# Moving the usual branch outcome to the front, two score chains, fillers in the first waits, late weights last

## The chip, the cores and the metric

The kernel runs on one core of a Trainium2 chip. The metric is device time in microseconds (us): the median of a few executions. A core has five engines with instruction streams of their own, which meet only through semaphores: TensorE (PE, matrix products into PSUM; PEld is its weight load), VectorE (DVE), ScalarE (ACT), GpSimd (POOL) and SyncE (SP), which here starts nearly all DMA transfers. Sixteen DMA engines serve all queues.

## The reference

Two layers over 272 positions (16 learned meta tokens and 256 frames) of width 1024, all float32. Layer 0 mixes tokens by latent attention with 16 heads, layer 1 by gated linear attention; each is followed by a mixture of 32 experts in 4 groups, of which every token uses two of one group.

```python
for i in range(DEPTH):                       # DEPTH = 2
    hn = rms_norm(h, norm_mix[i])
    h = h + (mla_mixer(hn, ...) if i % 2 == 0 else gla_mixer(hn, ...))
    h = h + hier_moe(rms_norm(h, norm_ffn[i]), w_rg[i], b_rg[i], w_re[i], b_re[i], w_gate[i], w_up[i], w_down[i])
return h[:, N_META:N_META + S]

def hier_moe(t, w_rg, b_rg, w_re, b_re, w_gate, w_up, w_down):
    g_logits = t @ w_rg + b_rg                               # 4 groups
    g_sel = argmax(g_logits); p_g = softmax(g_logits)[g_sel]
    e_logits = (t @ w_re + b_re).reshape(-1, 4, 8)[g_sel]     # 8 experts of that group
    top_p, top_i = top_k(softmax(e_logits), 2)
    gates = one_hot(experts) * top_p / sum(top_p) * p_g
    out = 0
    for e in range(32):                                      # D_EXPERT = 256
        hid = silu(t @ w_gate[e]) * (t @ w_up[e])
        out = out + gates[:, e:e + 1] * (hid @ w_down[e])
    return out
```

## The kernel before, in words

The stages follow one another: `norm(0)` and `mla()` (latent attention), the output product `mixer_out(0, ...)` with the routing of layer 0 woven in, `moe(0)`, then `second_layer()`, that is `norm(2)`, `gla()` with `mixer_out(1, ...)`, and `moe(1)`. The order of each engine's instructions is written out by hand.

**First stage.** PE starts with seven products on zeroed memory (L1377), turns the two frame tiles and the meta tokens as each arrives (`norm`, `turn`, L704 to L715; ident is the identity matrix that arrives with the first transfer), and multiplies by the first weights (L856) once DVE has written the turned rows and the weights have landed, in two halves of 20 products.

**Routing.** In `mixer_out` (L728) PE interleaves the output products of the second frame tile (L725) with the routing of the earlier tiles: the scores of 36 columns (4 groups and 32 experts) by eight products that accumulate over the width (`logits`, L834), copied from PSUM by ACT (L1530 to L1533), turned back to tokens by `logits_turned` (L770, product L774), and read by DVE's `route` (L1903), a chain of some twenty small operations. Each engine works in order: DVE's last residual addition (L1713) stands behind the route. The last tile's scores come later, token by token (L783). Then the first group of rows is gathered (L819).

**Expert layer.** The experts go in 8 groups of 4; each group has three parts of 4 MB (gate and up in two, down in one), 24 parts a layer, each of two halves. SP (`experts`, L532) issues the parts into a ring of 12 halves as PE's reads (`FAST.read`) free them; all go through one queue in the order of issue. Between parts 11 and 12 of layer 0 it also issues the router weights of layer 1 and the small weights `late` of the linear attention (L544 to L546). They are awaited through `in_moe` (at least 48) by the low-rank product of `gla` and by the routing of layer 1. Behind the last part come the weights of the linear attention (L579 on).

**The branch.** Each expert serves at most 32 tokens in the usual pass. If one has more, a flag is set (L2078), and PE, DVE, ACT and SP take a branch with further rounds. With these inputs no expert has more. On PE the flag is read before the first group (L1205); after the first four groups, PE takes one of two blocks (L1228 to L1236): both hold the late groups (`late_groups`) and `then`, which for layer 0 is the whole second layer. So PE's program contains the second layer twice, and the branch of layer 1 lies inside that of layer 0. `unread` (L1024) are identity products whose results nobody reads.

**The end.** SP stores the output in six transfers as DVE completes it, waits for them, and all five engines meet in a closing barrier (L122).

Of the kernel before, what the change touches and what calls it, by code (L numbers as in the profile page):

```python
# [26 lines left out]
P = 128  # L27
# [37 lines left out]
ROUTER = (KD + 1) * (NG + NE)  # L65
LATE = KD * QUAD + GH + GDV // P
BY_TOKEN = 192


def constants():  # L70
# [55 lines left out]
def build(nc, a, out, ctx):  # L126
# [237 lines left out]
    HT0 = [sum(NORM_TILES[:i]) + sum(MORE_TURNS[:i]) for i in range(5)]  # L364
    IN_MOE = [16, 48]
    START = 7
    N_ROWS = 2 * MASK_ROWS

    wz = ring[:, 0:KD * (ZA + ZB)].rearrange("p (k n) -> p k n", k=KD)
# [125 lines left out]
    def _(sp):  # L495
# [36 lines left out]
        def experts(l, first):  # L532

            for halves, wait in first:
                sp.wait_ge(*wait)
                for q in halves:
                    if len(halves) > 1 and not split(l, q // 2):
                        if q % 2 == 0:
                            load_part(l, q // 2)
                    else:  # L540
                        load_half(l, q)
            done = sum(len(halves) for halves, _ in first)
            for p in range(done // 2, PARTS):
                if (l, p) == (0, PARTS // 2):  # L544
                    sp.dma_start(router[:, :], a["late"][:, ROUTER:2 * ROUTER]).then_inc(in_moe, 16)
                    sp.dma_start(late, a["late"][:, 2 * ROUTER:]).then_inc(in_moe, 16)  # L546
                if split(l, p):
                    for q in (2 * p, 2 * p + 1):
                        if q == NHALF:
                            for c in range(2):  # L550
                                if c == 0:
                                    sp.wait_ge(z1_or_chunk, 17 + l)
                                else:
                                    sp.wait_ge(FAST.read, read_by(l, 0))
                                o = c * HALF // 2
                                sp.dma_start(HALVES[place(l, q)][:, o:o + HALF // 2],
                                             source(l, p // 3, p % 3)[:, o:o + HALF // 2]).then_inc(landing(l, p)[0], 16)
                        elif q >= done:
                            sp.wait_ge(FAST.read, read_by(l, q - NHALF))
                            load_half(l, q)  # L560
                else:
                    sp.wait_ge(FAST.read, read_by(l, 2 * p + 1 - NHALF))
                    load_part(l, p)
            with sp.If(overflow(sp, l)):
                K = OVER[l]
                sp.wait_ge(FAST.read, read_by(l, 2 * PARTS - 1))
                with sp.Fori(0, ROUNDS) as r:
                    with sp.Fori(0, GROUPS) as g:
                        for t in range(3):
                            sp.dma_start(SLOT[t], source(l, g, t)).then_inc(over_landed[l][t], 16)  # L570
                        sp.wait_ge(K.read, 6 * GROUPS * r + 6 * g + 6)
                        sp.sem_inc(K.seen, 1)
                sp.wait_ge(moe_done, l + 1)
# [119 lines left out]
    def _(pe):  # L693
        def norm(n):

            if n == 2:
                for b in range(2):
                    for i in range(2):
                        pe.wait_ge(*((FAST.add, LAST_ADD[0] + i + 1) if b == 0 else H_DONE[n][i]))
                        turn(i, range(HK * b, HK * (b + 1)))  # L700
                pe.wait_ge(*H_DONE[n][2])
                turn(2)
                return
            for i in ORDER[n]:  # L704
                pe.wait_ge(*H_DONE[n][i])
                turn(i)

        def turn(i, ks=range(KD)):
            if i == 2:
# [18 lines left out]
        def mixer_out(l, w, ahead=None):  # L728
# [3 lines left out]
            for i in range(2):  # L732
                for b in range(2):
                    if ahead:
                        ahead(i, b)
                    for k in range(KD):
                        if (l, i, b) == (0, 0, 0) and k < HK:
                            continue
                        if (l, i, b, k) == (0, 0, 1, 0):
                            pe.wait_ge(meta_squared, 1)  # L740
                            quads_summed(7, 0).then_inc(quad_done, 1)
                        if (i, b, k) == (1, 0, 2):
                            for t in ORDER[n][:-1]:
                                pe.wait_ge(*H_DONE[n][t])
                                turn(t)
                        if (i, b, k) == (1, 0, 6):
                            pe.wait_ge(hT_ok, HT0[n] + NORM_TILES[n] - 1)
                            pe.wait_ge(in_moe, IN_MOE[l])
                            logits(l, 5, COL[2] if NT[l] == 3 else META, COL[1])
                        if (i, b, k) == (1, 1, 2):  # L750
                            pe.wait_ge(lg_copied, 2 * l + 1)
                            pe.wait_ge(*HALF_ADDED[l])
                            logits_turned(ORDER[n][:-1])
                        mm = out_product(l, w, i, b, k)
                    mm.then_inc(out_done, 1)

# [10 lines left out]
            early_gathered(l)  # L767
            unread(4, BUSY[l])

        def logits_turned(tiles):  # L770

            for i in tiles:
                o = COL[1] if i == 2 else COL[i]
                mm = pe.transpose(ps[:, 6, (NG + NE) * i:(NG + NE) * (i + 1)], lgT[0:NG + NE, o:o + P], ident[0:NG + NE, 0:NG + NE])  # L774
            mm.then_inc(lg_turned, 1)

        def logits_by_token(l, i, ks):
# [56 lines left out]
        def logits(l, bank, c0, c1):  # L834

            for k in range(KD):
                mm = pe.matmul(ps[0:NG + NE, bank, 0:c1 - c0], wr[:, k, :], hT[:, k, c0:c1],
                               start=k == 0, stop=k == KD - 1)
            mm.then_inc(lg_done, 1)

        def meta_product(bank, src, ks, w, width):
# [187 lines left out]
        def moe(l, then=None):  # L1029
# [191 lines left out]
            def rounds():  # L1221
# [3 lines left out]
                        spilled(OVER[l], n, n + r + 1)  # L1225
                settled(pe, l)

            with pe.If(spills != 0):  # L1228
                late_groups(False)
                rounds()  # L1230
                if then:
                    then()
            with pe.If(spills == 0):
                late_groups(True)
                if then:
                    then()  # L1236

# [146 lines left out]
    def _(act):  # L1384
# [134 lines left out]
        def moe(l):  # L1519
# [8 lines left out]
            for i in ORDER[n]:  # L1528
                if i == 1:
                    act.wait_ge(lg_done, l + 1)  # L1530
                    if l == 0:
                        act.copy(lgT[0:NG + NE, COL[1]:POS].rearrange("p (j t) -> p j t", j=4), over(ps[0:NG + NE, 5, 0:QUAD], 4))
                    act.copy(lgT[0:NG + NE, META:COL[1]], ps[0:NG + NE, 5, META - c0:COL[1] - c0]).then_inc(lg_copied, 1)  # L1533
                    for b, done in ((0, HALF_ADDED[l]), (1, H_DONE[n][1])):
                        act.wait_ge(*done)
                        act.wait_ge(ffn_squared, rstd_count(n, 0))
# [139 lines left out]
    def _(dve):  # L1676
# [226 lines left out]
        def route(l, V):  # L1903
# [1 line left out]
            tiles = range(3)[V]  # L1905
            nt = len(tiles)
            first = c("first")
            dve.wait_ge(lg_turned, 2 * l + 1)
            W = NG + NE
            dve.wait_ge(rstd_ok, rstd_count(2 * l + 1, 0))  # L1910
            for i in tiles:
# [27 lines left out]
        def route_last(l):  # L1939
# [9 lines left out]
                link(STT(out, values, most_, order, ALU.is_equal, ALU.mult))  # L1949
                link(dve.tensor_reduce(place_, out, AX.X, ALU.max))  # L1950

            dve.wait_ge(lg_turned, 2 * l + 2)
            dve.wait_ge(rstd_ok, rstd_count(2 * l + 1, 1))
            link(STT(L[:, 1, :], ps[:, 6, BY_TOKEN:BY_TOKEN + NG + NE], rstd[:, 1:2], rb, ALU.mult, ALU.add))
            link(dve.tensor_reduce(best, lg, AX.X, ALU.max))
# [353 lines left out]
```

## Time and profile before

| | us |
|---|---|
| median of 3 runs | 679.11 (678.63 to 681.05) |
| span of the profiled execution, first to last instruction | 678.52 |
| PE busy | 630.3 (93%) |
| DVE busy | 231.4 (34%) |
| ACT busy | 128.5 (19%) |
| POOL busy | 50.9 (8%) |
| DMA queue of the data: 233.0 MB | 81.8% of 16 engines |

The profiled execution's span is 0.59 us below the median of the timed runs; what lies around it is taken as that. A busy PE is not a PE at its peak: matmuls are pipelined, and their shown durations overlap. "Granted clock" is the share of 2.4 GHz that TensorE was given; it has two levels here, 1.0 and 0.5. A float32 product is two instructions. "Idle before" names what ended an engine's wait; "issue" is a wait for nothing that the profile shows.

### The profile page before, as it was taken

The numbers are of one execution on the slowest core, as the hardware profiler recorded it, in microseconds if no ns is written. First come the engines' busy times: TensorE is split into PE (matmuls) and PEld (weight loads), VectorE is DVE, ScalarE is ACT, GpSimd is POOL, SyncE is SP. The second block draws the span as 40 slices with busy tenths as digits, with TensorE's granted clock in tenths as the row PEclk, the third lists the DMA queues.
The fourth block names the chain that finished last, engine by engine and source line by source line (L and its number), as shares of the span: only waits on it lengthen the run. The fifth ranks groups of instructions, "written<-read, shape, count | busy, mean of one in ns | idle before, by whom it ended". The sixth has DMA issues, their size and how long they took to land.

```text
span 678.5 us, 9528 instructions
## 1 busy us (share of the span) xinstructions
PE 630.3 (93%) x4125; PEld 342.0 (50%) x4125; DVE 231.4 (34%) x486; ACT 128.5 (19%) x284; POOL 50.9 (8%) x73
## 2 busy tenths in 40 slices
PE   7999999999999997999899999999999998688677
PEld 6744876455445445345368645654644442323323
DVE  2136864145221120121055996431721121201102
ACT  2145763111010000100023323221221000000001
POOL 1134100000000000000030710010000000000000
PEclk8999999999999996999999999999999999979789
DMA  9910492949999999999992416979899999999996
GB/s 354 380 46 1 190 426 84 422 183 379 427 431 431 437 431 424 429 427 424 427 437 93 185 63 258 394 309 433 345 411 443 426 428 428 426 430 433 432 418 245
DMA packets 12831, 233.89 MB, mean 345 GB/s; under 512 B 1648, under 2 KB 3184, under 8 KB 3952
## 3 DMA queue, kind: packets, MB, share of 16 engines
q1 hardware_dynamic: 12368, 233.02, 81.8%
q8 instruction: 37, 0.61, 0.4%
q10 hardware_dynamic: 416, 0.18, 0.1%
q14 instruction: 10, 0.08, 0.0%
HBM read 232.15 MB, written 1.05 MB: 344 GB/s over the span
## 4 chain that ended last, share of the span: by engine, by line
PE 79%; DMA 15%; another core or an unknown queue 2%; ACT 1%; issue 1%; DVE 1%; SPq 0%; DVEq 0%
PE ps L1069 14%; PE ps L725 8%; PE ps L819 8%; PE ps L1293 7%; DMA mem<-in_experts 7%; DMA rows<-in_experts 7%; PE ps L1084 6%; PE ps L1110 6%; PE ps L906 4%; PE ps L1281 4%; PE ps L856 3%; PE ps L811 2%; PE ps L846 1%; DMA mem<-in_mla_w_in 1%
## 5 line engine op out<-in xcount | busy, mean ns | idle before, releaser
L1069 PE MATMUL ps<-mem,hT 128*32 128x512 f32 x896 | 107.9, 625 | 16.7 <-DMA mem<-in_experts 16.5
L2038 DVE TENSOR_TENSOR mem<-mem,ps 128x256 f32<-128x256 f32 x16 | 9.7, 608 | 181.1 <-ACT mem L1552 181.1
L1069 PEld LDWEIGHTS ps<-mem,hT 128*32 128x32 f32 x896 | 28.4, 114 | 81.0 <-issue 58.9
L819 PE MATMUL ps<-mem,rows 128*128 128x128 f32 x480 | 63.2, 290 | 5.3 <-issue 4.9
L819 PEld LDWEIGHTS ps<-mem,rows 128*128 128x128 f32 x480 | 58.6, 201 | 13.0 <-issue 10.7
L725 PE MATMUL ps<-mem,hT 128*128 128x512 f32 x128 | 57.5, 598 | 0.0
L1110 PE MATMUL ps<-hT,mem 128*128 128x512 f32 x120 | 55.7, 606 | 0.3
L1084 PE MATMUL ps<-mem 128*32 128x512 f32 x368 | 42.0, 595 | 5.8 <-ACT mem L1556 5.1
L2033 DVE TENSOR_TENSOR hT<-ps,gn 128x512 f32<-128x512 f32 x32 | 22.1, 691 | 51.7 <-PE ps L811 34.7
L1110 PEld LDWEIGHTS ps<-hT,mem 128*128 128x128 f32 x120 | 21.5, 189 | 33.4 <-issue 33.4
L725 PEld LDWEIGHTS ps<-mem,hT 128*128 128x128 f32 x128 | 23.5, 190 | 26.9 <-issue 26.8
L1552 ACT ACTIVATE mem<-ps 128x256 f32<-128x256 f32 x16 | 9.9, 618 | 106.2 <-PE ps L1069 106.2
L906 PE MATMUL ps<-mem 128*128 128x512 f32 x68 | 30.0, 597 | 0.0
L1293 PE MATMUL ps<-mem,rows 128*128 128x512 f32 x64 | 28.2, 594 | 0.0
L1548 ACT COPY mem<-ps 128x272 f32<-128x272 f32 (+1 forms) x16 | 6.1, 380 | 115.0 <-PE ps L1054 115.0
L2042 DVE COPY hT<-ps 128x512 f32<-128x512 f32 x14 | 9.7, 692 | 52.3 <-PE ps L1084 52.3
L1281 PE MATMUL ps<-hT,mem 128*128 128x272 f32 (+1 forms) x112 | 25.6, 388 | 0.0
L1084 PEld LDWEIGHTS ps<-mem 128*32 128x32 f32 x368 | 11.0, 109 | 28.7 <-issue 21.0
L1281 PEld LDWEIGHTS ps<-hT,mem 128*128 128x128 f32 x112 | 21.2, 190 | 3.7
L1293 PE MATMUL ps<-mem,hT 128*128 128x512 f32 x48 | 21.8, 594 | 0.0
L811 PE MATMUL ps<-mem,h 16*128 16x128 f32 x128 | 17.4, 311 | 4.7 <-issue 4.2
L856 PE MATMUL ps<-hT,mem 128*128 128x272 f32 x80 | 20.5, 420 | 1.0 <-DMA mem<-in_mla_w_in 1.0
(362 smaller groups left out, 761.2 us busy)
## 6 DMA issues: line engine op xcount, KB each, us to landing
mem<-in_experts SPq DMA_DIRECT2D x33, 4096.0 KB, 29.4
mem<-in_experts SPq DMA_DIRECT2D x12, 2048.0 KB, 29.3
rows<-in_experts SPq DMA_DIRECT2D x6, 4096.0 KB, 31.2
mem<-in_gla_parts SPq DMA_DIRECT2D x3, 4096.0 KB, 13.4
rows<-in_experts SPq DMA_DIRECT2D x4, 2048.0 KB, 34.3
mem<-in_mla_o SPq DMA_DIRECT2D x1, 4096.0 KB, 29.8
mem<-in_experts SPq DMA_DIRECT2D x4, 1024.0 KB, 6.0
mem<-in_gla_parts SPq DMA_DIRECT2D x2, 2048.0 KB, 44.3
```

The source lines that it names most:

```text
L725: return pe.matmul(ps[:, OUT[l][2 * i + b], :], hT[:, k, META + i * P:META + (i + 1) * P], w[:, k, b * 512:(b + 1) * 512], start=k == 0, s ...
L811: mm = pe.matmul(spot(k), h2[R, m * P:(m + 1) * P], Sg[R, 2, :], start=first and k % HK == 0, stop=not first, skip_group_check=True)
L819: mm = pe.matmul(spot(k), rows[:, k * P:(k + 1) * P], Sg[:, i, :], start=first and k % HK == 0, stop=not first, skip_group_check=True)
L856: mm = pe.matmul(ps[:, (5 + m) % 8, 0:POS], wz[:, k, m * P:(m + 1) * P], hT[:, k, :], start=k == 0, stop=k == KD - 1)
L906: mm = pe.matmul(ps[:, b, :], cT[:, k, COL[i]:COL[i] + P], w, start=m == 0, stop=k == ks[-1])
L1069: mm = pe.matmul(ps[32 * j:32 * j + 32, 2, :], xe[:, k, 32 * j:32 * j + 32], w[:, c, j, :], start=k == 0, stop=k == KD - 1)
L1084: mm = pe.matmul(ps[32 * j:32 * j + 32, b, :], hidT[:, k, 32 * j:32 * j + 32], w[:, j, k, :], start=k == 0, stop=k == 1)
L1110: pe.matmul(ps[:, ACC[i][b], :], back[:, COL[i]:COL[i] + P], ysb[:, b * 512:(b + 1) * 512], start=first, stop=True, skip_group_check=True) ...
L1281: mm = pe.matmul(b[:, 0:POS - c0], w[:, k, n * GDK:(n + 1) * GDK], hT[:, k, c0:POS], start=k == 0, stop=k == KD - 1)
L1293: mm = pe.matmul(b, rows[:, k, :], w[:, k, :], start=k == 0 and n != 2, stop=k == HK - 1, skip_group_check=True)
L1552: act.activation(hid_q, ps[:, 2, 0:FE].rearrange("p (q k) -> p q k", k=2), ACT.Silu).then_inc(K.silu, 1)
L2033: TT(xe[:, 4 * b:4 * b + 4, :], ps[:, b, :].rearrange("p (k q) -> p k q", k=4), rep(gn[:, norm_n, 4 * b:4 * b + 4], P), ALU.mult).then_inc ...
```

## The change

- `norm` sends 5 identity products behind the transposes of the second frame tile and 4 behind those of the meta tokens (bank 7, before the first input products). `norm(2)` returns earlier and is not affected.
- `logits` puts the even steps of its sum to output partitions 0 to 35 and the odd ones to 64 to 99. ACT copies both halves. `logits_turned` becomes products with a part of the identity, called twice; the second call accumulates onto the first, one output product later and behind a wait for it. DVE waits for the second.
- SP issues `late` and the router weights of layer 1 after the loop over the 24 parts of layer 0, in that order, instead of before part 12.
- PE's two blocks behind the branch change places.

```diff
+ODD = 64
+    FRAMES_BUSY, META_BUSY = 5, 4
@@ experts (SP)
             for p in range(done // 2, PARTS):
-                if (l, p) == (0, PARTS // 2):
-                    sp.dma_start(router[:, :], a["late"][:, ROUTER:2 * ROUTER]).then_inc(in_moe, 16)
-                    sp.dma_start(late, a["late"][:, 2 * ROUTER:]).then_inc(in_moe, 16)
                 if split(l, p):
...
+            if l == 0:
+                sp.dma_start(late, a["late"][:, 2 * ROUTER:]).then_inc(in_moe, 16)
+                sp.dma_start(router[:, :], a["late"][:, ROUTER:2 * ROUTER]).then_inc(in_moe, 16)
             with sp.If(overflow(sp, l)):
@@ norm (PE)
                 turn(i)
+                if i:
+                    unread(7, (FRAMES_BUSY, META_BUSY)[i - 1])
@@ mixer_out (PE)
                         if (i, b, k) == (1, 1, 2):
                             pe.wait_ge(lg_copied, 2 * l + 1)
                             pe.wait_ge(*HALF_ADDED[l])
-                            logits_turned(ORDER[n][:-1])
+                            logits_turned(ORDER[n][:-1], 0)
+                        if (i, b, k) == (1, 1, 3):
+                            pe.wait_ge(lg_turned, 3 * l + 1)
+                            logits_turned(ORDER[n][:-1], ODD)
                         mm = out_product(l, w, i, b, k)
@@ logits_turned (PE)
-        def logits_turned(tiles):
-            for i in tiles:
+        def logits_turned(tiles, r):
+            R = slice(r, r + NG + NE)
+            for n, i in enumerate(tiles):
                 o = COL[1] if i == 2 else COL[i]
-                mm = pe.transpose(ps[:, 6, (NG + NE) * i:(NG + NE) * (i + 1)], lgT[0:NG + NE, o:o + P], ident[0:NG + NE, 0:NG + NE])
+                mm = pe.matmul(ps[:, 6, (NG + NE) * i:(NG + NE) * (i + 1)], lgT[R, o:o + P], ident[R, R],
+                               start=not r and not n, stop=r == ODD, skip_group_check=True)
@@ logits (PE)
             for k in range(KD):
-                mm = pe.matmul(ps[0:NG + NE, bank, 0:c1 - c0], wr[:, k, :], hT[:, k, c0:c1],
-                               start=k == 0, stop=k == KD - 1)
+                o = ODD * (k % 2)
+                mm = pe.matmul(ps[o:o + NG + NE, bank, 0:c1 - c0], wr[:, k, :], hT[:, k, c0:c1],
+                               start=k < 2, stop=k >= KD - 2)
@@ moe (PE)
+            with pe.If(spills == 0):
+                late_groups(True)
+                if then:
+                    then()
             with pe.If(spills != 0):
                 late_groups(False)
                 rounds()
-                if then:
-                    then()
-            with pe.If(spills == 0):
-                late_groups(True)
                 if then:
                     then()
@@ moe (ACT)
-                    if l == 0:
-                        act.copy(lgT[0:NG + NE, COL[1]:POS].rearrange("p (j t) -> p j t", j=4), over(ps[0:NG + NE, 5, 0:QUAD], 4))
-                    act.copy(lgT[0:NG + NE, META:COL[1]], ps[0:NG + NE, 5, META - c0:COL[1] - c0]).then_inc(lg_copied, 1)
+                    for R in (slice(0, NG + NE), slice(ODD, ODD + NG + NE)):
+                        if l == 0:
+                            act.copy(lgT[R, COL[1]:POS].rearrange("p (j t) -> p j t", j=4), over(ps[R, 5, 0:QUAD], 4))
+                        ins = act.copy(lgT[R, META:COL[1]], ps[R, 5, META - c0:COL[1] - c0])
+                    ins.then_inc(lg_copied, 1)
@@ route, route_last (DVE)
-            dve.wait_ge(lg_turned, 2 * l + 1)
+            dve.wait_ge(lg_turned, 3 * l + 2)
-            dve.wait_ge(lg_turned, 2 * l + 2)
+            dve.wait_ge(lg_turned, 3 * l + 3)
```

## Rows read from the trace of the kernel before

**Rows 1.** The page: span; the last chain's share by engine; queue of instruction transfers.

```profile
span 678.5 us, 9528 instructions
...
q8 instruction: 37, 0.61, 0.4%
...
PE 79%; DMA 15%; another core or an unknown queue 2%; ACT 1%; issue 1%; DVE 1%; SPq 0%; DVEq 0%
```

**Rows 2.** The chain in order of time: start us, us, what.

```profile
10.19 11.09 PE ps L856 x40
...
21.88 9.36 PE ps L856 x40
...
256.49 4.18 issue
...
297.77 44.43 DMA rows<-in_experts
```

**Rows 3.** DMA by stretch: from:to and length in us, PEclk, DMA share, GB/s.

```profile
163.00:253.00 90.00, 1.00 1.01 430
253.00:273.00 20.00, 0.74 1.02 434
273.00:342.00 69.00, 1.00 1.00 427
...
220.00:225.00 5.00, 1.00 0.94 384
```

**Rows 4.** PE by stretch: from:to, length, busy (instructions), granted clock, DMA share, GB/s.

```profile
7.70:11.10 3.40, 1.35 (x6) 1.00 0.99 406
11.10:14.50 3.40, 3.40 (x10) 0.50 1.08 433
...
260.60:270.40 9.80, 9.73 (x44) 0.50 0.99 423
```

**Rows 5.** PE in time: start us, us, engine, line, operation [idle before].

```profile
1.23 3.26 PE L1377 MATMUL ps<-mem 128*128 128x128 f32 x14 [1.23 <-POOL mem L605]
...
8.76 0.44 PE L711 MATMUL ps<-cst,h 128*128 128x128 f32 x2 [1.25 <-DMA h<-in_meta_tokens]
...
329.40 1.60 PE L1027 MATMUL ps<-cst 128*128 128x128 f32 x12
```

**Rows 6.** Routing of layer 0, PE and DVE in time, as above.

```profile
137.77 2.15 PE L837 MATMUL ps<-hT,router 128*36 128x144 f32 x16
139.85 3.70 PE L725 MATMUL ps<-mem,hT 128*128 128x512 f32 x8
143.48 0.31 PE L774 MATMUL ps<-cst,mem 36*128 36x36 f32 x2
143.72 5.42 PE L725 MATMUL ps<-mem,hT 128*128 128x512 f32 x12
...
149.18 0.69 DVE L1713 TENSOR_TENSOR rows<-rows,ps 128x512 f32<-128x512 f32 x1 [0.21 <-PE ps L725]
```

**Rows 7.** Routing of layer 1, DVE in time, as above.

```profile
480.37 0.69 DVE L1713 TENSOR_TENSOR rows<-rows,ps 128x512 f32<-128x512 f32 x1 [0.83 <-PE ps L725]
```

**Rows 8.** The chain: products half as wide and full, of 256 elements.

```profile
89.30 0.58 PE ps L976 x4
...
352.23 1.92 PE ps L1241 x8
```

**Rows 9.** SP's issue of the router weights of layer 1, in time.

```profile
201.00 0.43 SPq L545 DMA_DIRECT2D router<-in_late  x1
```

**Rows 10.** Sequencer rows by line: ns min/median/max, first and last start in us.

```profile
L1228 PEldq COMPARE_BRANCH  x2: 5898/6309/6720, 253.8 to 574.5; - x2
...
L2090 DVEq COMPARE_BRANCH  x2: 69/70/72, 319.9 to 645.9; - x2
...
L122 PEldq DRAIN  x1: 813/813/813, 675.0 to 675.0; - x1
...
L122 SPq DRAIN  x1: 7/7/7, 678.3 to 678.3; - x1
```

**Rows 11.** DMA issues: out, queue, count, KB each, median us from issue to landing.

```profile
out<-rows SPq DMA_DIRECT2D x4, 128.0 KB, 1.9
```

## Prediction

> **What bounds the kernel now.** I read the page first: TensorE (PE) is busy for most of the span, and the chain that ended last is 79% PE and 15% DMA [rows 1]. A share over 678.5 us hides that the kernel has stages with different limits, so next comes the chain in order of time, and beside it the DMA windows. The reader is to see two kinds of stage. In the two stretches before and between the expert layers (0 to 160 us: latent attention and routing; 342 to 491 us: linear attention and routing) the chain runs through PE with short waits for VectorE (DVE) and ScalarE (ACT). In the expert stages the chain jumps into one DMA transfer, of 44.43 us in layer 0, that ends at 342.2 us [rows 2], and the windows show why: from 163 to 342 us the 16 DMA engines are busy all the time at 427 to 434 GB/s [rows 3]. PE reads the weights faster than they arrive; the stage ends when the last half of the last expert part lands, however early PE was. So a microsecond taken from PE before 160 us or between 342 and 491 us counts in full; one taken from PE inside an expert stage counts nothing; bytes taken out of the stream ahead of the last half count at the rate of the stream; and what comes after the last matmul counts only where it outlasts the output stores.
>
> **Part 1, identity products in the first waits.** Nine products are added on PE, five behind the transposes of the second frame tile and four behind those of the meta tokens; nothing is removed. In the window from 7.7 to 11.1 us PE is busy for 1.35 us of 3.40, and in the next 3.4 us its granted clock is 0.50, the lower of its two levels, 1.2 instead of 2.4 GHz [rows 4]. The first 20 input products with their 40 instructions take 11.09 us there, the next 20 take 9.36 [rows 2]: 1.73 us is what the low clock costs. An identity product is two instructions; twelve take 1.60 us at full clock [rows 5], 0.27 us a product. PE stood idle for 1.25 us before the meta transposes began at 8.76 us [rows 5], thus from 7.51 us. Five products end at 7.51 + 1.33 = 8.84, so these start 0.08 us late and end at 8.84 + 0.44 = 9.28; four more end at 10.35, where the input products began at 10.19 for their weights [rows 2]: 0.16 us late. If the filled gap keeps the clock up, the net is 0.16 - 1.73 = -1.57 us. Other end: at the low clock a product costs 0.47 us (14 instructions of the seven at the start in 3.26 us [rows 5]); then 9 of them end near 12.1 us and the part costs up to +1.9 us. I take -1.55, since the clock was full before and after the gap. All that follows up to 160 us is issued by PE's progress, the expert loads too, so it is carried on.
>
> **Part 2, early router scores by two chains.** The eight score products now alternate between output partitions 0 to 35 and 64 to 99; each half is copied by ACT (two copies more in layer 0, one in layer 1, which has 3 us until its copies are waited for), and two sets of small products add the halves back, the second one output product later. The products take 2.15 us in layer 0 [rows 6]; layer 1 has as many on 128 columns instead of 144, an eighth less. That such a pair can run side by side is seen at two products of 64 columns width: four instructions of 256 elements take 0.58 us, where eight at full width take 1.92, thus 0.96 for four [rows 8]. For 36 columns the trace has no pair, so the saving lies between 0 and 1.0 us a layer; I take 0.95. Against it, one more visit of small products on PE; two transposes now occupy 0.31 us and the next product starts 0.24 us after them [rows 6]: 0.2 us. PE gains 0.75 us a layer. But the route on DVE waits for the second set, and an output product lies ahead of it: eight instructions, four products, take 3.70 us [rows 6], so 0.9 each. Its start moves by -0.95 + 0.9 + 0.1 = 0. In layer 0 the route ends at 148.97 us: the last residual addition behind it on DVE starts at 149.18 after 0.21 us of idle time [rows 6]; that is all the cover, so with the route unmoved the stage gains about 0.1 us: what is late next is the route itself. In layer 1 DVE idled 0.83 us there for PE [rows 7], so the 0.75 go through. Sum -0.85. Other end, no pairing: PE +0.2, the route +1.0, thus +0.85 in layer 0 and +0.2 in layer 1: +1.05.
>
> **Part 3, late small weights behind the last expert half.** Two transfers, of 324 and 262 columns of 128 rows (0.17 and 0.13 MB), move on SP's queue from the middle of expert layer 0 to behind its last half and ahead of the linear-attention weights. On SP each costs 0.43 us to issue [rows 9], hidden in both places, since SP next waits for PE's reads. In the stream they cost 0.30 MB / 430 GB/s = 0.70 us by bytes; the window in which they land, 220 to 225 us, moved 384 GB/s [rows 3], 0.23 MB less than at 430, and with their own 0.30 MB the experts lost 0.53 MB = 1.2 us. I take 0.9. The last half lands that much sooner. What now stands behind them lands at the same time as before, as the bytes up to there are the same. Sum -0.9; ends -1.2 and 0.
>
> **Part 4, the usual outcome in front.** Before, PE's sequencer jumps over the block for overflowing experts, which holds a copy of all that follows, and then enters the usual block. The two compare-and-branch instructions took 6.72 and 5.90 us [rows 10]; in layer 0 PE shows 4.18 us of it as "issue" at 256.49 [rows 2], and from 260.6 to 270.4 us the clock is 0.50 [rows 4], another 4.9 us. The change takes both jumps away from there. I count nothing for it: the DMA window around it, 253 to 273 us, shows 434 GB/s [rows 3], so the stream didn't wait for PE, and PE's lead of some 9 us ends as a longer wait for the next part. If the cover were gone it would be up to -9 us.
>
> What is added comes at the end. The usual block of layer 1 lies inside that of layer 0, so behind the last product PE must now jump over the overflow block of layer 1 and at once over that of layer 0, before it can join the closing barrier. Before, PE enters its closing drain at 675.0 us and SP, which waits for the output stores, at 678.3 [rows 10]: a cover of 3.3 us. No row shows a PE jump while the DMA queues are quiet. The lower end is DVE's branch over a short block, 0.07 us [rows 10]; the upper end is 6.72 + 5.90 = 12.6 us for the two. The profile has 37 transfers of kind "instruction" on a queue of their own [rows 1]; if a jump waits for one of these, it waits less when the queues are quiet, where a transfer (an output store) takes 1.9 us from issue to landing [rows 11]. I take a value between: half way from 1.9 to 6.3, the mean of the two, is 4.1, which is also near the idle time of 4.18. Two make 8.2 us. The queue behind the instruction is PE's drain alone, and all engines wait for it in the barrier.
>
> The Trainium skill, Advanced Engine Details and Errata, section Control Flow Timing, gives about 108 ns for a compare-and-branch; by that the tail would cost nothing. PE's rows differ from it more than fiftyfold, DVE's agree. The skill's Runtime: NRT & Kernel Launch, section Instruction fetch mechanics, says why both can be: a taken branch to code that isn't at hand waits for it to be fetched.
>
> Each of PE's overflow blocks holds a copy of the late expert groups, where DVE's block is short, so I go by PE's rows.
>
> **The sum**, against the profiled execution (span 678.5 us; the timed median, 679.1, is 0.6 above it). Parts 1 to 3: -1.55 - 0.85 - 0.9 = -3.3 us, so the output stores would end the span at 675.2. PE reaches the first jump at 675.0 - 3.3 = 671.7, leaves the second at 679.9, and with the barrier's last 0.2 us (SP's drain at 678.3, span 678.5) the span is 680.1. With the 0.6: 680.7 us.
>
> **The rivals.**
> - The closing jumps cost what they did under load, 12.6 us, from the moment PE's last product is issued. Span 671.7 + 12.6 + 0.2 = 684.5, time 685.1: slower. For it: both rows that exist. Against it: those were taken with the DMA queues full. It decides from 10 us for the pair on.
> - The closing jumps are as short as DVE's. The stores end the span: 675.2, time 675.8. For it: the DVE row. Against it: both PE rows. The Trainium skill's section on control flow, named above, gives this time too.
> - PE's stall was on the path after all, so its 9 us come back in layer 0: 680.7 - 9 = 671.7. Against it: the DMA windows and the transfer that closes the chain.
> - The two chains don't run side by side: +1.9 against my sum, 682.6.
> - The nine products don't hold the clock up: 680.7 + 1.7 = 682.4.
>
> **How the numbers follow.** Forecast 50%, with its own range 678 to 682.5 (the pair of jumps at 5.5 to 10 us); loaded jumps 20%; free jumps 8%; stall on the path 5%; chains apart 10%; clock not held 7%. What a measurement can tell from no change is about 0.5%, 3.4 us: 675.7 to 682.5. Faster holds the stall case and half of the free jumps: 0.09. Slower holds the loaded jumps, half of the two cases that end at 682.4 to 682.6, and a little of the forecast's upper end: 0.30. Same 0.61. The range from 675.8 to 685.2 leaves out the stall case and the ends beyond.
>
> **What would show it.** Right: full clock from 10 to 15 us and the first input products at some 9.4 us; score products at about 1.1 us, with the last residual addition of layer 0 waiting for nothing but the route; no PE idle in the middle of expert layer 0, but longer waits for DMA soon after; the last half landing some 2.5 us sooner in layer 0; and at the end two compare-and-branch rows of 3 to 5 us each, with SP in the barrier waiting for PE. Wrong: closing branches under 2 us, an expert stage that is shorter by more than parts 1 to 3 explain, or a low clock that remains in the first waits.

## The result, and the profile after

The changed kernel takes 684.02 us (median of 4 runs, 683.46 to 684.98), the kernel before on the same chip 679.68 (4 runs, 678.63 to 681.05): 1.0067 times as long, with a 95% interval of 1.0051 to 1.0084, so 4.3 us slower by the medians, 4.6 by the ratio. The time lies in the range given; the forecast of no change does not hold by the half per cent set in the prediction.

The page after, its head and its transfers of instructions (cf. [rows 1]):

```profile
span 681.7 us, 9585 instructions
q8 instruction: 36, 0.59, 0.4%
PE 77%; DMA 15%; DVE 2%; another core or an unknown queue 2%; ACT 1%; issue 1%; SPq 0%; DVEq 0%
```

The chain of waits after (start, us, what), the rows that answer to [rows 2] and, from L847 on, to [rows 6]:

```profile
10.48 9.40 PE ps L866 x40
20.48 9.36 PE ps L866 x40
30.50 1.91 PE ps L916 x4
...
136.44 1.11 PE ps L847 x16
137.55 3.63 PE ps L729 x8
141.18 0.56 PE ps L782 x4
141.74 1.05 PE ps L729 x2
142.79 0.58 PE ps L782 x4
143.40 0.43 DVE mem L1924 x2
...
158.57 3.64 PE ps L1079 x32
...
286.55 48.93 DMA rows<-in_experts
```

The low clock at 11 us is gone, the score products take half their time, and the stall in the middle of layer 0 is gone from the chain, which now meets its DMA transfer earlier (a piece "DMA" is a transfer from issue to landing, not PE's wait for it; PE's idle time comes later, with 6.51 us busy of the ten from 290 to 300, where it was 9.54). But the two sets of small products (L782) take 0.56 and 0.58 us.

The rows of PE's sequencer at its branches and of the closing barrier (ns min/median/max, first and last start), which answer to [rows 10]; L1238 is the branch in the middle of each layer, L1242 the pair at the end:

```profile
L1238 PEldq COMPARE_BRANCH  x2: 63/78/92, 253.0 to 572.7; - x2
L1242 PEldq COMPARE_BRANCH  x2: 4256/4582/4909, 672.1 to 676.4; - x2
L123 SPq DRAIN  x1: 7/7/7, 676.9 to 676.9; - x1
L123 PEldq DRAIN  x1: 65/65/65, 681.4 to 681.4; - x1
```

The two long branches (5.90 and 6.72 us before) are now 0.06 and 0.09; two of 4.26 and 4.91 stand behind PE's last product. SP has its stores done at 676.9, PE arrives at 681.4: it ends the kernel, where SP did before.

Where the time went, by stages of the profiled executions, is read from the same five landmarks in every profile of this study, nine of which are shown (start of the first output rows L906/L916, of layer 0's first expert product, of the linear attention's first products L1281/L1291, of layer 1's first expert product, and ACT's closing drain):

| kernel | first output rows at | to layer 0's experts | layer 0's experts | linear attention | layer 1's experts |
|---|---|---|---|---|---|
| before (profile shown ahead) | 31.90 | 127.41 | 194.84 | 135.55 | 183.11 |
| before, once more | 30.51 | 127.39 | 194.68 | 135.55 | 183.25 |
| part 1 | 31.16 | 127.39 | 194.69 | 135.55 | 183.17 |
| part 2 | 30.35 | 128.06 | 194.52 | 135.38 | 184.41 |
| part 3 | 32.12 | 127.41 | 193.93 | 135.55 | 183.21 |
| parts 1, 3 | 31.46 | 127.41 | 193.71 | 135.55 | 183.39 |
| parts 1 to 3 | 30.46 | 128.06 | 199.41 | 135.37 | 183.22 |
| part 4 | 30.30 | 127.40 | 194.30 | 135.55 | 182.37 |
| after (parts 1 to 4) | 30.50 | 128.07 | 193.79 | 135.38 | 182.16 |

After minus before: -1.40 + 0.66 - 1.05 - 0.17 - 0.95 = -2.91 us at the last landmark, which is also what PE's sequencer shows behind its last product (672.09 against 675.00). Then the tail takes it back: from there to the end of the span 9.6 us instead of 3.5.

### The profile page after: what moved, and what is told of

It reads as the page before. It is cut to its first block, busy times and chain, and to the rows that moved or that the text cites. A ratio compares the mean times of both kernels' runs of the same rounds, so it can differ in the third digit from the quotient of the medians.

```text
span 681.7 us, 9585 instructions
## 1 busy us (share of the span) xinstructions
PE 628.8 (92%) x4152; PEld 338.7 (50%) x4152; DVE 231.4 (34%) x486; ACT 129.0 (19%) x287; POOL 50.8 (7%) x73
## 3 DMA queue, kind: packets, MB, share of 16 engines
HBM read 232.15 MB, written 1.05 MB: 342 GB/s over the span
## 4 chain that ended last, share of the span: by engine, by line
PE 77%; DMA 15%; DVE 2%; another core or an unknown queue 2%; ACT 1%; issue 1%; SPq 0%; DVEq 0%
PE ps L1079 14%; PE ps L828 7%; DMA rows<-in_experts 7%; PE ps L1303 7%; PE ps L729 7%; DMA mem<-in_experts 7%; PE ps L1094 6%; PE ps L1120 6%; PE ps L916 4%; PE ps L1291 4%; PE ps L866 3%; PE ps L820 2%; PE ps L856 1%; DMA mem<-in_mla_w_in 1%; PE ps L936 1%
## 5 line engine op out<-in xcount | busy, mean ns | idle before, releaser
L828 PE MATMUL ps<-mem,rows 128*128 128x128 f32 x480 | 59.6, 280 | 0.5 <-ACT mem L1560 0.5
L828 PEld LDWEIGHTS ps<-mem,rows 128*128 128x128 f32 x480 | 55.3, 192 | 7.5 <-issue 5.0
L916 PE MATMUL ps<-mem 128*128 128x512 f32 x68 | 30.0, 597 | 0.0
L1291 PE MATMUL ps<-hT,mem 128*128 128x272 f32 (+1 forms) x112 | 25.6, 388 | 0.0
L1291 PEld LDWEIGHTS ps<-hT,mem 128*128 128x128 f32 x112 | 21.2, 190 | 3.7
L1079 PE MATMUL ps<-rows,hT 128*32 128x512 f32 x128 | 17.9, 710 | 4.6 <-DMA rows<-in_experts 4.6
L916 PEld LDWEIGHTS ps<-mem 128*128 128x128 f32 x68 | 12.7, 190 | 16.1 <-issue 16.1
```

Source lines behind the costliest of these rows:

```text
L828: mm = pe.matmul(spot(k), rows[:, k * P:(k + 1) * P], Sg[:, i, :], start=first and k % HK == 0, stop=not first, skip_group_check=True)
L916: mm = pe.matmul(ps[:, b, :], cT[:, k, COL[i]:COL[i] + P], w, start=m == 0, stop=k == ks[-1])
L1079: mm = pe.matmul(ps[32 * j:32 * j + 32, 2, :], xe[:, k, 32 * j:32 * j + 32], w[:, c, j, :], start=k == 0, stop=k == KD - 1)
L1291: mm = pe.matmul(b[:, 0:POS - c0], w[:, k, n * GDK:(n + 1) * GDK], hT[:, k, c0:POS], start=k == 0, stop=k == KD - 1)
```

## The experiments

Times are medians in us, with the ratio to the kernel before in the same set of runs (its medians: 679.75, 679.14, 679.3 in the three sets).

### Part 4 alone, and everything but part 4

The order of the two blocks alone, in the kernel before:

```diff
-            with pe.If(spills != 0):
-                late_groups(False)
-                rounds()
-                if then:
-                    then()
             with pe.If(spills == 0):
                 late_groups(True)
                 if then:
                     then()
+            with pe.If(spills != 0):
+                late_groups(False)
+                rounds()
+                if then:
+                    then()
```

> The kernel before with the usual outcome in front in both layers, and nothing else of the change. Theory (closing jumps): PE ends where it ended before, 675.0, two jumps of 9.2 us stand behind it, where before the stores covered 3.3 us: span +5.9 us, and about 1 us more outside the span as after: 685.5 to 687. Rival A (the order costs nothing): 679 to 680. Rival B (the stall was on the path and its end now comes back): 676 or less, the last half of layer 0 landing 4 us or more sooner than before.

684.38, 1.0077 [1.0061, 1.0092]: +5.2 us [4.1, 6.3]. That is 1.1 us under the expected band: the extra microsecond outside the span did not come (683.68 - 681.9 = 1.8 us, as in the other kernels). The closing jumps took 4.26 and 5.04 us; PE was done at 681.6, SP at 676.9.

The changed kernel with the old order in both layers (parts 1 to 3):

> The changed kernel with the old order of the two blocks in both expert layers: parts 1 to 3 alone. Theory (closing jumps): the trace after shows PE's last product 2.9 us sooner and 9.2 us of two compare-and-branch instructions behind it; without these the stores end the span. Time 676.0 to 677.5 us, 2 to 3 us below the kernel before; the two PE branches of 6 to 7 us are back in the middle of layer 0 and hide there, the last half of layer 0 lands within 0.5 us of where it lands after. Rival A (the order costs nothing, one of parts 1 to 3 loses): 683 us or more. Rival B (the stall in the middle was on the path): the last half of layer 0 lands 4 us or more later than after, time 681 us or more.

682.96 (679.55 to 686.0 in 12 runs), 1.0041 [1.0025, 1.0056]: a miss by 5.5 us. Without any closing jump parts 1 to 3 were 2.8 us slower than before. The profiled execution was the slowest of the twelve, so its waits are not the median's. Its chain, in the middle of layer 0:

```profile
255.70 4.54 issue
260.24 0.82 PE ps L820 x8
261.06 1.58 PE ps L828 x6
262.64 3.53 issue
266.17 2.50 PE ps L828 x10
...
346.09 1.86 PE ps L1101 x32
...
357.93 2.16 PE ps L1291 x10
```

Behind the landing of the jump (the place in the code that it goes to), after 8 + 6 product instructions, PE waits a second time for nothing that the profile shows, 3.53 us, and its granted clock is low for longer: 0.54 from 260 to 270 us and 0.50 from 270 to 280, where the kernel before had 0.51 and 0.97 (this kernel first, then the one before):

```profile
260.00:270.00 10.00, 6.23 (x29) 0.54 1.04 446
270.00:280.00 10.00, 9.54 (x42) 0.50 1.01 433
```

```profile
260.00:270.00 10.00, 9.33 (x43) 0.51 0.98 421
270.00:280.00 10.00, 9.54 (x59) 0.97 1.02 437
```

From there to 358 us the chain no longer meets a DMA: PE is the bound of layer 0's end. A second loss stands at the kernel's end: the last store lands 3.87 us after its issue, where it is 1.9 in the kernel before (last section).

With the usual block in front in layer 0 alone, and in layer 1 alone (each leaves one closing jump):

```diff
+            if l == 0:            # l == 1 in the other kernel
+                with pe.If(spills == 0):
+                    late_groups(True)
...
+                with pe.If(spills != 0):
...
+            else:
+                with pe.If(spills != 0):
...
+                with pe.If(spills == 0):
...
```

> The changed kernel with the usual outcome in front in layer 0 alone; layer 1 has the old order. One closing jump is left, that over the block of layer 0, which is the longer one in code; the jump in layer 1's middle is back. Theory: the jump of 4 to 5 us ends near PE 672.5 + 0.1 + 4.9 = 677.5, about where the stores end anyhow: span 677.5 to 678, time 678 to 679.5, some 5 us below the changed kernel. Rival A (the two jumps cost nothing or not by the piece): within 1 us of the changed kernel. Rival B: the jump's price goes with the length of the code jumped over, then this one keeps most of the 9.2 us: 681 or more.

679.9, 1.0015 [1.0003, 1.0027], 0.4 us above the expected band.

> The changed kernel with the usual outcome in front in layer 1 alone; layer 0 has the old order. One closing jump is left, over the block of layer 1; the two branches in layer 0's middle are back. Theory: one jump of 4.3 us from 672.1, PE done at 676.4, under the stores: span 676.5 to 677.5, time 677 to 678.5. Rival A: within 1 us of the changed kernel. Rival B (price by the length of code): the shorter of the two, under 3 us, so no later than with the old order in both: 676 to 677.5, and the kernel with layer 0 alone in front stays above 681.

683.53, 1.0052 [1.0032, 1.0072]: a miss by 5 us. This kernel keeps the old order in layer 0, the chain shows waits of 4.51 and 2.84 us there, layer 0's experts take 195.94 us, and PE is again the bound; the last store is late too (3.07 us). The profiled execution, of 681.63, lies 1.9 below the median, so these account for its own miss of some 3 us and not for all of the median's. At the end both kernels have one jump, of 4.07 and of 3.88 us, over the longer and the shorter block: the price hardly goes with the length. PE is done at 676.82 and 679.09, just ahead of SP (677.38 and 679.63). So one jump is covered by the stores and two are not.

### Each of the other parts alone

> The kernel before with part 1 alone (nine identity products in the first waits, 18 PE instructions more). As predicted: the 1.7 us of low clock goes, -1.55 us: 678.2. Rival A, from the kernel with the new order alone: it has no added product and yet shows the full clock at 11 us, so the low clock there comes and goes by itself, and the products gain only in the executions that have it: 678.5 to 679.5. Rival B, from the two kernels that keep the old order in layer 0: with the added instructions PE waited a second time, 2.8 and 3.5 us, behind the landing of the jump in layer 0 and ran 14 to 20 us at the low clock, so that layer 0 ended late. If the added instructions alone do that, it shows here too: 681 to 683, with a second wait for issue near 263 us.

680.45, 1.0017 [1.0006, 1.0029]: no gain, +1.2 us, between the bands of the two rivals. The chain of part 1 alone, and below it that of the kernel before, run once more:

```profile
5.36 3.68 PE ps L717 x16
9.03 1.23 PE ps L1030 x10
10.26 0.22 PE ps L714 x2
10.48 0.89 PE ps L1030 x8
11.37 9.17 PE ps L859 x40
```

```profile
10.45 9.43 PE ps L856 x40
20.48 9.37 PE ps L856 x40
30.51 7.92 PE ps L906 x18
```

In this execution of part 1 the 16 transposes at 5.4 us took 3.68 us, in the changed kernel 8 of them took 1.09. That is 0.23 us each instead of 0.14, the pace of the lower clock; no row shows the granted clock there, since the trace's record of it starts only at 9.14 us in this execution (4.25 in the other). The nine products then queue behind them and push the input products to 11.37. And the kernel before, without the products, has the full clock at 11 us in this execution.

> The kernel before with part 2 alone (two score chains and two visits of small products). As predicted: -0.85 us: 678.9. Revised theory from the trace after: each visit of small products takes 0.56 us in layer 0 instead of 0.24, the route there starts about 1 us later against the products before it, layer 0's first expert product is 0.7 us late, layer 1 gains 0.2: +0.5 us, 680.3. Rival (second wait in layer 0 by the added instructions): 682 to 684, with two waits for issue between 255 and 270 us.

679.91, 1.001 [0.9999, 1.0021], +0.7 us: the sign of the revised theory, though the interval holds 1. The stages are sharper: all six profiles with part 2 take 128.05 to 128.07 us up to layer 0's experts, the eight others 127.39 to 127.41, thus +0.66; the linear attention is 0.17 shorter.

> The kernel before with part 3 alone: two small transfers behind layer 0's last half. It adds no PE instruction, so the stall in layer 0 should be as before, one wait of some 4.2 us. As predicted: the last half lands 0.9 us sooner and the time falls by 0.9: 678.8. Rival A: PE, late from its stall, is not in time for the earlier landing, and the gain is under 0.4: 679.3 to 679.8. Rival B: the spread of the old order with parts 1 to 3 (679.6 to 686.0) comes from this part: a median over 681.

679.25, 0.9991 [0.998, 1.0002], -0.6 us. The last half's transfer ends the chain as before, sooner:

```profile
298.23 43.28 DMA rows<-in_experts
```

It lands at 341.51 where it was 342.20 [rows 2], although this execution's expert layer began 0.2 us later, with one stall of 4.48 us ahead of it; layer 0's experts take 193.93 us instead of 194.84.

> The kernel before with parts 1 and 3, the old order and one score chain: the candidate by the sum of the prediction without its two losing parts. By the prediction's terms -1.55 - 0.9 = 677.3. Theory now (the stall in layer 0 is near the path, and longer with added PE instructions): like part 1 alone within 1 us; below 678.5 only if no second wait shows near 263 us; if it shows, 681 to 683.

680.15 (678.08 to 684.14), 1.0016 [0.9999, 1.0032]: not the sum of its parts' predicted gains, and with a wide spread. The second wait shows, 1.07 us in layer 0 and 5.32 in layer 1.

### Code that never runs

If the second wait comes where a fetched piece of code ends, its place behind the landing is set by how much code stands ahead of the landing. The rows fit: 23 product instructions behind the landing with part 1 (8 + 15, in both kernels that have it without part 2), 14 with parts 1 and 2, and part 2 adds 9 ahead of there. In layer 1 it is 22 before, 4 with part 1 (18 more) and 10 with part 2 (12 more). To test it, identity products were written into layer 0's overflow block, which is not run:

```diff
             with pe.If(spills != 0):
+                if l == 0:
+                    unread(7, 10)      # 14 in the two others
                 late_groups(False)
```

> The kernel with parts 1 to 3 and the old order, with ten identity products written at the head of layer 0's overflow block, which is not run: nothing that runs is changed, but the usual block behind it begins 20 PE product instructions further on. Theory (second wait at the end of a fetched piece of code): after the landing in layer 0 PE waited a second time behind 23 product instructions with part 1, behind 14 with parts 1 and 2, 9 fewer, which is what part 2 adds ahead of there; so the piece's end lies fixed and the landing moves. 20 more put the end ahead of the landing: the second wait of 3.5 us goes, the low clock after it lasts 10 us instead of 20, the linear attention's products that began at 357.9 begin at 352.4 to 353.5, and the median falls from 683.0 to 680 to 681. Rival (the wait is chance, or queueing under load): still there, 682 to 684.

679.58 (678.47 to 680.37), 0.9997 [0.9986, 1.0007]: by the ratios 3.0 us below the same kernel without the ten, a little under the expected band, and the spread is gone. The one wait that is left, and layer 0's end:

```profile
257.10 3.86 issue
260.96 1.23 PE ps L820 x8
262.20 3.71 PE ps L828 x16
...
296.17 45.51 DMA rows<-in_experts
...
353.63 3.45 PE ps L1293 x16
```

The chain is back in the DMA, and layer 0's experts take 193.71 us, not 199.41. But the shift did a second thing: the last store lands after 1.91 us instead of 3.87. In the two profiled executions layer 0 gives 5.7 us and the store 2.0, while the medians differ by 3.0 in all; how these 3.0 divide, the runs don't show.

> The kernel before with fourteen identity products at the head of layer 0's overflow block, which is not run. By the same theory the end of the piece lies 23 + 18 = 41 product instructions behind the landing before; 28 more put it 13 behind: a second wait of about 3 us shows in layer 0 near 263 us, behind 12 to 14 product instructions, PE becomes the bound of layer 0's end, and the kernel is slower by 1 to 3.5 us though it runs the same instructions: 680.3 to 683. Rival (the added instructions as such, or chance): no second wait, 679 to 680, as before.

682.36 (679.14 to 683.31, 8 runs), 1.0041 [1.0027, 1.0056]: 2.8 us slower than before with nothing else run. The second wait stands where it was computed, behind 8 + 5 product instructions:

```profile
258.32 1.23 PE ps L811 x8
259.55 1.36 PE ps L819 x5
260.92 2.87 issue
263.79 2.71 PE ps L819 x11
```

The profiled execution was the quickest of the eight (span 676.7), and in it PE still reached the last half in time (the chain goes on into that half's transfer, of 41.88 us). Its last store lands after 1.89 us, as in the kernel before, so the loss is not at the end there. That PE was the bound in the six runs of 681.6 and more is argued from the two kernels above, not shown.

> Parts 1 and 3 with one score chain and the old order, with fourteen identity products in the overflow block that is not run. Theory: the second waits of 1.07 us in layer 0 (behind 23 instructions) and of 5.3 us in layer 1 (behind 4) both go, since 28 put both ends ahead of the landings: 0.5 to 1.2 us below the same kernel without them, 679 to 679.7, about level with the kernel before or a little below. Rival: the waits in these places were hidden by the weights' stream: no change, 680.2.

679.19, 0.9991 [0.9977, 1.0006]: 0.25% (by the two intervals, 0.03 to 0.47) below the same two parts without the padding; both second waits are gone, and the last store takes 1.9 us in either. This and part 3 alone are the best versions measured. Neither can be told from the kernel before.

The single packets of the traces show what PE waits for. All 22 far jumps in the middle of a layer end 1.37 to 1.54 us after a 16 KB transfer of kind "instruction" has landed, and all eleven second waits end 1.37 to 1.57 us after the next such transfer has (parts 1 to 3 in the old order: they land at 258.63 and 264.60, and PE goes on at 260.04 and 266.17). At the end of the kernel the first or only jump ends 1.41 to 1.51 us after a landing, the second of a pair 1.88 and 2.05. A transfer doesn't name the engine that it serves; that these are PE's is read from the constant distance. The difference between a jump in the middle and one at the end lies ahead of the transfer: it starts 3.4 to 4.6 us after the branch there, and 1.0 to 1.9 us at the end. That the weights' stream makes this difference is argued, since no run has a quiet middle.

> The kernel before once more, unchanged: what two sets of runs of one kernel differ by (expected under 0.1%, 0.7 us), and a second profile of it. If the low clock at 11 us comes and goes by itself, this profile shows it or not with even chance; where it does not, the first input products take 9.4 us instead of 11.1 and the span is 676.5 to 677.3 instead of 678.5.

679.97, 1.0007 [0.9995, 1.0019]: differences under 0.2% are not to be read from medians here. The span of its profile is 677.1 with the full clock at 11 us, 1.4 us less than in the profile shown ahead; its twelve times form two groups, six from 678.64 to 679.43 and six from 680.51 to 681.02.

## Why the prediction was right or wrong

**The base.** The profiled execution's span of 678.5 was set against the median of other runs, and 0.6 us was taken to lie outside the span. In nearly every run of this study time minus span is 1.7 to 2.1 us; for the changed kernel 683.46 - 681.7 = 1.8. So the profiled execution had itself taken about 680.3, and the prediction in its own terms is a span of 680.1 and a time of 681.9. This step failed by 1.2 us.

**Part 1 (predicted -1.55).** In the pair of profiles it was -1.40, for the reason given. But the low clock at 11 us is an accident of the execution: of six profiles without the added products two have it ([rows 2, 4] and part 3 alone, 11.09 us), four don't (9.40 to 9.43). Both have their first transposes at the fast pace, 8 in 1.09 to 1.10 us; so has one of the four without it. With the products none of eight has it; but where the first transposes ran at the slow pace throughout (16 in 3.67 or 3.68 us, three of the eight) the products delay the input products, to 11.37, 11.68 and 12.08 us. The output rows start at 30.92 on the mean of six profiles without, and at 30.81 on the mean of eight with the products: by these profiles the part is worth about nothing. The step that failed is "the clock was full before and after the gap", taken from one execution for all. The other end, 0.47 us a product at the low clock, rests on the pace of the first products alone: no row shows the granted clock there.

**Part 2 (predicted -0.85, stages +0.49).** The pairing works: the score products of layer 0 fall from 2.15 us [rows 6] to 1.18 in the same view. The route's start on DVE before, and after with the last residual addition behind it (before, that is in [rows 6]):

```profile
143.83 0.42 DVE L1912 SCALAR_TENSOR_TENSOR mem<-ps,small,router 128x36 f32<-128x36 f32 x2 [1.27 <-PE ps L774]
```

```profile
143.40 0.42 DVE L1924 SCALAR_TENSOR_TENSOR mem<-ps,small,router 128x36 f32<-128x36 f32 x2 [3.21 <-PE ps L782]
148.45 0.68 DVE L1725 TENSOR_TENSOR rows<-rows,ps 128x512 f32<-128x512 f32 x1
```

What failed is the term of 0.2 us for "one more visit": a visit is no longer two transposes but four product instructions, 0.56 and 0.58 us for the two where the one of before occupied 0.24 [rows 6]. PE gains 0.97 and gives back 0.90, and the route on DVE starts at 143.40 us, where 143.83 before less the 1.40 of part 1 would be 142.43: 1.0 late. The last residual addition then waits for nothing but the route, as foretold, but its start, which the prediction held to be unmoved, is what moved. In layer 1, where 0.75 us were to go through, the stage is 0.17 shorter.

**Part 3 (predicted -0.9).** Right: four profiles with it and the stall covered average 193.80 us for layer 0's experts, five with the old place 194.69, thus -0.89. All parts together, PE begins the products of layer 0's last half at 340.45 us where it was 342.25: 1.8 sooner, not the 2.5 foretold, since part 2 took from it.

**Part 4, the middle (predicted 0).** Right for the code of before: part 4 alone changes layer 0's experts by -0.4. Wrong with parts 1 and 2 in place: in layer 0 PE's lead covers a stall of about 4 us and the low clock behind it, and in the two profiles with 7 to 8 us it did not. The second wait hung on where the landing lies in the code, and parts 1 and 2 had moved it. So the new order also took away what their added instructions cost with the old order: 2.8 us by the medians, the late last store included. The rival "stall on the path" was named against the kernel before, where it was false.

**Part 4, the end (predicted 8.2 us, cover 3.3).** Right in mechanism and place, down to the transfer of code that each jump waits for, which the prediction held possible and the packets show; the pair took 9.29 us from 672.09 to 681.37 (4.26 and 4.91, and 0.12 between and behind), 1.1 more than the value between bounds gave; that this value came so near is in part luck, since no row had a jump at a quiet place. The cover of 3.3 us is confirmed: 676.88 - 673.57 in the second profile of before.

**The sum.** By parts: 0 + 0.49 - 0.89 = -0.4 for parts 1 to 3 (with the padding they measured -0.2 [-1.0, +0.5]) and +5.2 for part 4 measured alone: +4.8, where +4.6 [3.5, 5.7] was measured. Against that stand -3.3 and +4.9 predicted, +1.6 in all. Of the 3.0 us between the two, part 1 carries 1.55, part 2 1.34 and part 4 0.3, less 0.2 that the parts don't add up to. The pair of profiled executions gives another account of the same result: there part 1 did gain its 1.40, from a profile that lay 0.6 above the median; the base then carries 1.2 us, part 2 1.3 and the tail 1.2, and layer 1's experts, 0.95 shorter, give some of it back. That the time lies in the range is partly luck: the range was wide enough to hold gains of 2.9 us that did not come, and the rival nearest to it, 685.1, rests on jumps of 12.6 us that were 9.3. The rules of the Trainium skill that were weighed hold as the prediction took them: the 108 ns of Advanced Engine Details and Errata, section Control Flow Timing, is not PE's price here (3.88 to 7.10 us in all far jumps of all kernels). The Trainium skill's Runtime: NRT & Kernel Launch, section Instruction fetch mechanics, has code fetched in sequence by blocks of 16 KiB, with a taken branch breaking the sequence; the trace agrees (36 transfers with 0.59 MB, 16 KB each, on the queue of kind "instruction") and adds the second wait, which ends with the next such transfer.

What stays open: layer 1's experts vary from 182.2 to 184.4 us between kernels with no order that these runs explain; and part 1 alone is 1.2 us slower, where the stages of its one profile show no such loss. And whether part 1 gains in the executions that would have the low clock isn't shown: the kernel before has times in two groups 2 us apart, its one profile in the upper group (680.3) has the low clock and its one in the lower (678.89) has not. The second wait falls with its distance from the landing (in layer 0 1.07 and 1.09 us behind 23 instructions, 2.84 to 3.53 behind 13 or 14; in layer 1 5.13 and 5.32 behind 4, 4.27 behind 10, 1.15 to 3.13 behind 22), but it scatters. The packets tell why: the next transfer starts 3.0 to 4.5 us after the jump's end, and PE waits for what is left until about 1.4 us after its landing. Behind 22 instructions it is 3.13 us where PE ran them in 2.9, and 1.15 to 1.20 where it took 4.4 to 5.3.

## What to carry to other kernels

In this kernel a taken jump over a long block took 3.9 to 5.0 us at the quiet end and 5.9 to 7.1 in the middle of the weights' stream, and a second wait of up to 5.3 us followed where the fetched code ended. Code that never runs, standing ahead of the landing, moved a kernel by 3 us in either direction, by these waits and by a fetch among the last stores. So before an edit of a tuned program is judged by its time, look for new waits for "issue" behind its jumps. And one profile is one execution: where a gap or a clock is to be worth 1.5 us, look at a second profile first.

## What was not expected of the hardware

The last output store landed 1.89 to 1.91 us after its issue in nine of fourteen profiles, and after 3.07 to 3.87 in the five in which a transfer of instructions fell among the last stores. The DMA view of the last stores, after (673.4 to 676.8 us), and of the kernel before run once more (674.8 to 676.8):

```profile
q1 hardware_dynamic: 302, 0.27, 24.4%
q8 instruction: 1, 0.02, 1.7%
out<-rows SPq DMA_DIRECT2D x1, 128.0 KB, 3.4
```

```profile
q1 hardware_dynamic: 314, 0.27, 41.2%
out<-rows SPq DMA_DIRECT2D x1, 128.0 KB, 1.9
```

So in all four kernels with a closing jump the stores that were to cover it came later. The kernel with layer 0 alone in front, whose jump is covered, is by the ratios 1.2 us slower (1.0015 against 0.9997; by the two intervals, 0.1 to 2.3) than the padded kernel with the same three parts, whose last store lands in 1.91 us instead of 3.29; that the store is the cause fits and is not shown alone. Nor does it take a jump: parts 1 to 3 had such a transfer among the last stores (3.9 us), and the ten products that are never run moved it away (1.91).
